# Two mixers of a decoder step whose first products start chunk by chunk inside the norm, without the barrier between

## What was changed

The fence at the end of the norm ahead of both mixers is taken out on PE, ACT and DVE. The cuts of the first two HGRN weight groups move from the head of the mixer into the norm: on ACT between the squares, on DVE ahead of the scaling. The first forget and query products run together, chunk by chunk, each chunk as soon as its bf and rest parts are there. The first latent product likewise waits for one chunk at a time. The two numbers of fences that GpSimd waits for go down by one each.

```diff
@@ -116,7 +116,7 @@
 
 
 
-FFN0_DONE, HGRN_DONE, FFN3_DONE = 2, 4, 9
+FFN0_DONE, HGRN_DONE, FFN3_DONE = 2, 3, 8
 
 
 WS = 24
@@ -791,12 +791,13 @@
                     last = one_tile(bank, buf, k, first + k, hi, bf, rest, start and k == 0, stop and k == n - 1)
                 return last
 
-            def one_tile(bank, buf, k, chunk, hi, bf, rest, start, stop):
-                for w, x in ((WH, hi), (WB, rest), (WL_, bf)):
+            def one_tile(bank, buf, k, chunk, hi, bf, rest, start, stop, weights=None):
+                w_hi, w_bf, w_rest = weights or (WH, WB, WL_)
+                for w, x in ((w_hi, hi), (w_bf, rest), (w_rest, bf)):
                     for hf in range(2):
                         last = pe.matmul(PS[:, bank + hf, 0:HT], w[:, buf, k * P:(k + 1) * P],
                                          x[:, chunk, hf * HT:(hf + 1) * HT],
-                                         start=start and w is WH, stop=stop and w is WL_)
+                                         start=start and w is w_hi, stop=stop and w is w_rest)
                 return last
 
             def product_by_pass(g, bank, buf, n, first, hi, bf, rest, start, stop, weights=None, between=None):
@@ -853,8 +854,6 @@
                         last = pe.matmul(PS[:, hf, 0:HT], ONES, Y[:, c, hf * HT:(hf + 1) * HT],
                                          start=(c == 0), stop=(c == DC - 1))
                 last.then_inc(sums_ready, 1)
-                if s % 3 == 1:
-                    fence()
 
             def post_norm(s):
                 pe.wait_ge(acc_ready, s + 1)
@@ -1014,8 +1013,20 @@
                     else:
                         sums()
 
-                project(0, FORGET, 2)
-                project(0, QUERY, 0)
+                def first_projections():
+
+                    for c in (FORGET, QUERY):
+                        pe.wait_ge(w_bf_ready, hgrn_group(0, c) + 1)
+                        pe.wait_ge(w_rest_ready, hgrn_group(0, c) + 1)
+                    for k in range(DC):
+                        pe.wait_ge(bf_ready, NORM_OF[1] * DC + k + 1)
+                        pe.wait_ge(rest_ready, NORM_OF[1] * DC + k + 1)
+                        for c, bank in ((FORGET, 2), (QUERY, 0)):
+                            last = one_tile(bank, c % 2, k, k, GHH, GHB, GHL, k == 0, k == DC - 1, (GWH, GWB, GWL))
+                            if k == DC - 1:
+                                last.then_inc(part_done, 1)
+
+                first_projections()
                 pe.wait_ge(vec_in, 64)
                 with pe.Fori(0, HG - 1) as h:
                     head(h, True)
@@ -1118,7 +1129,14 @@
 
             def mla():
                 base = LOADS["latent"]
-                for c in range(4):
+                slot = w_ready(pe, base, 0, 0)
+                for k, weights in enumerate(tiles(slot, 0, DC)):
+                    pe.wait_ge(hid_ready, 4 * DC + k + 1)
+                    for hf in range(2):
+                        last = pe.matmul(PS[:, hf, 0:HT], weights, H[:, k, hf * HT:(hf + 1) * HT],
+                                         start=(k == 0), stop=(k == DC - 1))
+                last.then_inc(m_proj, 1)
+                for c in range(1, 4):
                     if c % 2 == 0:
                         slot = w_ready(pe, base, 0, c // 2)
                     product(2 * c, tiles(slot, (c % 2) * DC, DC), rows_of(H, DC)).then_inc(m_proj, 1)
@@ -1343,6 +1361,8 @@
                 for c in range(DC):
                     if ffn and c in (2, 4):
                         cut_of(("up", s))(0, 0, c // 2 - 1)
+                    if s == 1 and c in (2, 4):
+                        hgrn_cut(0, (FORGET, QUERY)[c // 2 - 1])
                     if s:
                         act.wait_ge(x_ready, (s - 1) * DC + c + 1)
                     act.activation(Y[:, c, :], X[:, c, :], ACT.Square).then_inc(pre_sq, 1)
@@ -1356,8 +1376,6 @@
                     if s in NORM_OF:
                         act.drain()
                         act.activation(bf[:, c, :], dst[:, c, :], ACT.Copy).then_inc(bf_ready, 1)
-                if not ffn:
-                    fence()
 
             def post_norm(s):
 
@@ -1409,18 +1427,18 @@
                 staggered(act, stage, cut_of(stage), finish)
                 fence()
 
+            def hgrn_cut(h, c, ahead=0):
+
+                if c in (FORGET, GATE):
+                    w_ready(act, LOADS["hgrn"], h, 2 * ahead + HG_TILES[c][0])
+                cut_group(hgrn_group(h, c) + 4 * ahead, c % 2, hgrn_weights(c), DC * P, GWH, GWB)
+
             def hgrn():
-                def cut(h, c, ahead=0):
-
-                    if c in (FORGET, GATE):
-                        w_ready(act, LOADS["hgrn"], h, 2 * ahead + HG_TILES[c][0])
-                    cut_group(hgrn_group(h, c) + 4 * ahead, c % 2, hgrn_weights(c), DC * P, GWH, GWB)
+                cut = hgrn_cut
 
                 def projected(h, c):
                     act.wait_ge(part_done, hgrn_group(h, c) + 3)
 
-                for c in (FORGET, QUERY):
-                    cut(0, c)
                 act.wait_ge(lb_exp, 1)
                 act.activation(LB, LB, ACT.Exp).then_inc(lb_exp, 1)
 
@@ -1734,6 +1752,9 @@
                 if ffn:
                     for j in range(2):
                         cut_of(("up", s))(0, 0, j)
+                if s == 1:
+                    for c in (FORGET, QUERY):
+                        hgrn_cut(0, c)
                 dst = NORMED if ffn else H
                 dve.wait_ge(root_ready, 2 * s + 1)
                 tt(dst[:, :, NP_:T], X[:, :, NP_:T], bcast(R[:, NP_:T], 1, DC), ALU.mult)
@@ -1822,20 +1841,19 @@
                 dve.reciprocal(e, e)
                 dve.drain()
 
+            def hgrn_cut(h, c, ahead=0):
+
+                dve.wait_ge(w_hi_ready, hgrn_group(h, c) + (4 * ahead + 1))
+                tt(GWL[:, c % 2, :], hgrn_weights(c), GWH[:, c % 2, :].bitcast(F32), ALU.subtract)\
+                    .then_inc(w_rest_ready, 1)
+                if c in (QUERY, VALUE):
+                    dve.drain()
+                    dve.wait_ge(w_bf_ready, hgrn_group(h, c) + (4 * ahead + 1))
+                    dve.sem_inc(w_free, 1)
+
             def hgrn():
-
-                def cut(h, c, ahead=0):
-
-                    dve.wait_ge(w_hi_ready, hgrn_group(h, c) + (4 * ahead + 1))
-                    tt(GWL[:, c % 2, :], hgrn_weights(c), GWH[:, c % 2, :].bitcast(F32), ALU.subtract)\
-                        .then_inc(w_rest_ready, 1)
-                    if c in (QUERY, VALUE):
-                        dve.drain()
-                        dve.wait_ge(w_bf_ready, hgrn_group(h, c) + (4 * ahead + 1))
-                        dve.sem_inc(w_free, 1)
-
-                for c in (FORGET, QUERY):
-                    cut(0, c)
+                cut = hgrn_cut
+
                 dve.wait_ge(vec_in, 64)
                 tt(LMX, LB[:, 0, :], LB[:, 1, :], ALU.max)
                 dve.drain()
```

## What the kernel has to compute

```python
def modulate(x, g, shift, scale):
    return rmsnorm(x, g) * (1 + scale[:, None]) + shift[:, None]
...
        h = modulate(x, P['norm_pre'][layer, 1], mod[:, 1, 0], mod[:, 1, 1])
        if layer % 2 == 0:
            y, hg_s, ssm_s, conv_s = mixer_ab(h, layer, hg_s, ssm_s, conv_s, P)
        else:
            y, ckv, kpe = mixer_mla(h, pos0, past_ckv, past_kpe, P)
...
def mixer_ab(h, layer, hg_s0, ssm_s0, conv_prev, P):
    proj = h @ P['w_in_ab']
    q_a, f_a, i_a, g_a, z_b, xbc, dt_raw = jnp.split(proj, np.cumsum(AB_SIZES)[:-1].tolist(), axis=-1)
    ...
    log_f = jnp.log(lb + (1 - lb) * jax.nn.sigmoid(fr))
    k_a = (1 - lb) * jax.nn.sigmoid(-fr)
...
def mixer_mla(h, pos0, past_ckv, past_kpe, P):
    cq = rmsnorm(h @ P['mla_w_dq'], P['mla_g_q'])
    kv = h @ P['mla_w_dkv']
```

## Baseline

| | us |
|---|---|
| time, median of 3 runs | 3149.97 (3140.21 to 3153.35) |
| the profiled execution: its time | 3146.2 |
| the profiled execution: its span | 3144.4 |
| PE busy | 2903.4 (92%) |
| DVE busy | 1385.3 (44%) |
| ACT busy | 1325.0 (42%) |
| mean granted TensorE clock | 0.949 |

### Profiler output for the unedited kernel

One profiled execution on the slowest core, in us unless ns is written; L12 is line 12 of the kernel. 1 busy time (PEld: TensorE's weight loads), 2 busy tenths in 40 slices (PEclk: granted clock), 3 DMA queues, 4 the chain that ended last, 5 costly groups with the idle time before them and its releaser, 6 DMA issues.

```text
span 3144.4 us, 56333 instructions
## 1 busy us (share of the span) xinstructions
PE 2903.4 (92%) x22503; PEld 2465.3 (78%) x22503; DVE 1385.3 (44%) x2546; ACT 1325.0 (42%) x1798; POOL 40.4 (1%) x74
## 2 busy tenths in 40 slices
PE   5999997999899989899998999998989889899996
PEld 3899876888778867699887899876866557789996
DVE  2444237777655554544424444332124443454433
ACT  2554335555322225555434554332123334465542
POOL 0000000000000000000000000000000000000000
PEclk8999998999899889999999999999999998999998
DMA  6223441222112214222352223431355534322221
GB/s 232 87 101 123 171 153 48 74 72 78 64 57 83 90 57 170 93 103 95 114 189 98 81 93 120 171 132 60 109 161 154 171 98 181 127 81 93 98 93 64
DMA packets 58216, 349.21 MB, mean 111 GB/s; under 512 B 7473, under 2 KB 7810, under 8 KB 28546
## 3 DMA queue, kind: packets, MB, share of 16 engines
q1 hardware_dynamic: 52274, 322.85, 29.2%
q0 software_dynamic: 5840, 24.93, 2.2%
HBM read 335.30 MB, written 12.45 MB: 111 GB/s over the span
## 4 chain that ended last, share of the span: by engine, by line
PE 84%; DVE 8%; ACT 3%; DVEq 2%; issue 2%; DMA 1%; ACTq 0%; SPq 0%; POOL 0%
PE PS L815 53%; PE PS L780 10%; PE PS L829 2%; PE PS L983 2%; PE PS L797 2%; PE PS L1206 1%; PE PS L1188 1%; PE PS L1191 1%; PE PS L1167 1%; PE PS L853 1%; PE PS L948 1%; DMA weight_ring<-in_ada_w 1%; PE PS L1198 1%; DVE arena L2093 1%; PE PS L837 1%
## 5 line engine op out<-in xcount | busy, mean ns | idle before, releaser
L1719 DVE TENSOR_TENSOR w_rest<-weight_ring,w_hi 128x1024 bf16<-128x1024 f32 (+1 forms) x304 | 363.6, 1197 | 871.6 <-ACT w_hi L1370 866.5
L1370 ACT ACTIVATE w_hi<-weight_ring 128x1024 fp32r<-128x1024 f32 (+1 forms) x304 | 315.3, 1037 | 852.5 <-PE PS L815 844.6
L815 PE MATMUL PS<-hid_hi,w_hi 128*128 128x260 f32 x2688 | 363.4, 288 | 2.1 <-ACT w_hi L1370 2.1
L815 PEld LDWEIGHTS PS<-hid_hi,w_hi 128*128 128x128 f32 x2688 | 332.6, 189 | 5.5 <-issue 3.2
L815 PE MATMUL PS<-hid_rest,w_bf 128*128 128x260 bf16 x2688 | 329.7, 275 | 0.0
L815 PE MATMUL PS<-hid_bf,w_rest 128*128 128x260 bf16 x2688 | 327.8, 274 | 0.0
L1371 ACT ACTIVATE w_bf<-weight_ring 128x1024 bf16<-128x1024 f32 (+1 forms) x304 | 309.1, 1017 | 0.0
L815 PEld LDWEIGHTS PS<-hid_bf,w_rest 128*128 128x128 bf16 x2688 | 260.4, 97 | 40.3
L815 PEld LDWEIGHTS PS<-hid_rest,w_bf 128*128 128x128 bf16 x2688 | 247.1, 97 | 43.3
L780 PE MATMUL PS<-hidden,weight_ring 128*128 128x260 f32 x896 | 206.2, 393 | 12.8 <-ACTq L524 8.9
L780 PEld LDWEIGHTS PS<-hidden,weight_ring 128*128 128x128 f32 x896 | 175.5, 197 | 42.3 <-ACTq L524 9.3
(11 more groups left out here) (400 smaller groups left out, 4157.5 us busy)
## 6 DMA issues: line engine op xcount, KB each, us to landing
weight_ring<-in_ffn_gu SPq DMA_DIRECT2D x88, 1024.0 KB, 4.8
ada_chunks<-in_ada_w SPq DMA_DIRECT2D x40, 1536.0 KB, 6.6
weight_ring<-in_ffn_wd SPq DMA_DIRECT2D x32, 1408.0 KB, 5.9
weight_ring<-in_w_hgrn SPq DMA_DIRECT2D x16, 1024.0 KB, 4.8
weight_ring<-in_ada_w SPq DMA_DIRECT2D x8, 1536.0 KB, 8.1
weight_ring<-in_w_ssm SPq DMA_DIRECT2D x8, 1536.0 KB, 6.5
weight_ring<-in_mla_pairs SPq DMA_DIRECT2D x8, 1536.0 KB, 6.5
weight_ring<-in_w_out_ab SPq DMA_DIRECT2D x8, 1024.0 KB, 8.1
```

Of the source, the lines that this page charges most:

```text
L815: last = pe.matmul(PS[:, bank + hf, 0:HT], w[:, buf, k * P:(k + 1) * P], x[:, first + k, hf * HT:(hf + 1) * HT], start=start and w is w_hi ...
L1370: act.activation(hi[:, buf, 0:n], src, ACT.Copy).then_inc(w_hi_ready, 1)
L1719: tt(WL_[:, buf, 0:n], W[:, slot, j * DC * P:j * DC * P + n], WH[:, buf, 0:n].bitcast(F32), ALU.subtract).then_inc(w_rest_ready, 1)
```

## Expected

From the forget product on, a serial chain over the vector and scalar engines was taken to set the time; 6.3 us (HGRN start) plus 5.0 us (latent start) gave 11.3 us off 3150, so 3138.7 us, range 3128 to 3146.

## Measured

| | before | after |
|---|---|---|
| time, median (us) | 3149.20 (18 runs, 3140.21 to 3154.86) | 3137.05 (18 runs, 3129.66 to 3142.72) |
| the profiled execution: its time (us) | 3146.2 | 3142.72 |
| the profiled execution: its span (us) | 3144.4 | 3141.2 |
| mean granted TensorE clock | 0.949 | 0.950 |

The account below looks back on a forecast made before the run.

Parts of the forecast that it names:

- within half a per cent: Whole kernel: the time changes by less than half a per cent, chance 0.75, against 0.2 faster and 0.05 slower.
- the two terms: HGRN start and latent mixer start: forget product read about 6.3 us earlier, first latent product 5.0 us earlier.
- The HGRN term: HGRN start: both products end 2.1 us after the last rest, near 493.4, forget product read about 6.3 us earlier.
- The latent term: Latent mixer start: first product starts near 2132.5, keeps its 9.0 us and ends at 2141.6, 5.0 us saved.
- The feared way out: HGRN norm: late weights or weight cuts delay it up to 6 us, products start cold; no gain, about 3150 us.
- the feared case: HGRN start: the same no-gain case, engine starting cold in the interleaved products, about 3150 us.

## Looking back

### Why the prediction was right, and what it mis-sized

**The main cause.** The kernel became 12.0 us faster (3149.20 to 3137.05 us, ratio 0.9962, interval 0.9954 to 0.9970). In both traces of the changed kernel 11.0 us stand in the two stretches that were changed: 6.9 us from the HGRN norm's scaling to head 0's silu (41.24 to 34.34) and 4.1 us from the latent norm's scaling to the reader of the first product (16.46 to 12.35). Both come from the first product running while the norm still scales its chunks. (The "last rest" below is the bf16 remainder of the norm's last chunk, after which that chunk can be multiplied; the "reader" of a product is the first operation that takes its sum.) With the barrier out and the weights cut early, but the products whole and behind the norm, only 0.24 us of the 6.9 and nothing of the 4.1 remained, and the kernel took 3145.09 us against 3148.16 (interval of the ratio 0.9982 to 1.0000). The forecast was 3138.7 us, 11.3 us less, and "within half a per cent" as the likeliest case. Both held. That the total came within 0.7 us of the forecast is in part luck: the two terms missed in opposite directions (0.6 us too small and 0.9 us too large), and stretches that nobody changed moved by up to 4.2 us in one trace of the changed kernel.

**The path at the HGRN start: right.** The forecast said that a serial chain over the vector and scalar engines sets the time from the forget product on, and that whatever brings it forward is kept. The saving of 6.9 us stood unchanged at the first vector operation on the product (24.20 to 17.29 us after the scaling's start) and at head 0's silu, 17 us further on. That the query product is hidden is shown too: with only the forget product chunk by chunk the query product ended 6.4 us after the last chunk instead of 2.1, and silu came at 34.35 us all the same. The barrier, which the forecast named ahead of the product together with the first weight cut, was nearly free: ACT began that cut 0.08 us after the last rest, and with barrier and late cut both gone PE began 0.10 us after it instead of 1.28.

**The HGRN term: 6.3 forecast, 6.9 measured.** The forecast let the forget product end with the query product, 2.1 us after the last chunk, a lag taken from an FFN's first step. That lag was right for the pair of products: 2.07 us (493.49 to 495.56). But the forget product ends ahead of the query product in the last chunk. It was read 1.41 us after the last rest, so 7.05 us earlier than before. Of this 0.15 us was lost again, because DVE still had the lower bounds of the gates to work out, nine tiny operations that once were hidden behind the product; the last of them begins at 495.60 and the first operation on the product at 495.68. They are now what the chain starts after: with only the forget product chunk by chunk it was read 0.28 us sooner after the last rest, and DVE started on it 2.2 us after the last rest all the same.

**The clock at the HGRN start: part of the gain, not told in the forecast.** In the kernel before, the product began at half clock on the critical path. In the changed kernel that stretch lies in the shadow of the norm. The view of stretches of the changed kernel (length, then busy time with number of instructions for PE, PEld, DVE, ACT and POOL, then PEclk, DMA share and GB/s):

```profile
482.20:484.20 2.00, 1.99 (x9) 1.60 (x10) 1.93 (x4) 1.84 (x4) 0.00 (x0) 0.50 0.00 0
484.20:485.20 1.00, 1.00 (x6) 0.81 (x6) 0.93 (x3) 0.97 (x2) 0.00 (x0) 0.50 0.00 0
486.20:490.00 3.80, 3.80 (x36) 3.29 (x34) 3.58 (x8) 3.27 (x5) 0.00 (x0) 1.00 0.00 0
```

and of the kernel before:

```profile
480.00:492.50 12.50, 0.00 (x0) 0.00 (x0) 10.77 (x20) 10.40 (x16) 0.00 (x0) 0.50 0.00 0
492.50:496.00 3.50, 3.43 (x17) 3.41 (x18) 2.62 (x3) 2.77 (x3) 0.00 (x0) 0.55 0.00 0
496.00:500.00 4.00, 4.00 (x38) 3.54 (x37) 1.40 (x8) 0.47 (x2) 0.00 (x0) 1.00 0.74 260
```

0.50 is 1.2 GHz and 1.00 is 2.4 GHz. PE had been idle for some 18 us before and for 5.3 us in the changed kernel, and both times the product began at 1.2 GHz. In the kernel before this lasted some 3.1 us; by an estimate from that, half of it, 1.6 us, was lost on the way to the reader. In the changed kernel PE falls behind the chunks while slow and catches up by the sixth, as 12 matmuls take 1.4 us at full clock and a chunk comes every 1.72 us. Where it stays slow longer, it does not catch up: in one of two traces of the kernel with only the HGRN mixer changed, half clock lasted to 485, 6 us into the product instead of 3, and silu came 0.85 us later (35.19 instead of 34.34).

**The latent term: 5.0 forecast, 4.1 measured.** The start moved by 4.9 us, nearly as forecast, but the forecast took the product's 9.0 us over unchanged, and it took 9.8 us to its reader. This product is slower than its chunks from the first on, so half clock is not hidden here. It lasted longer, which the stretches show, first in the changed kernel:

```profile
2135.30:2136.30 1.00, 1.00 (x4) 0.80 (x3) 0.28 (x1) 1.00 (x2) 0.00 (x0) 0.50 0.08 16
2136.30:2137.30 1.00, 1.00 (x4) 0.70 (x3) 0.00 (x0) 0.85 (x2) 0.00 (x0) 0.50 0.00 0
2137.30:2138.30 1.00, 1.00 (x6) 0.88 (x5) 0.00 (x0) 0.00 (x0) 0.00 (x0) 0.96 0.00 0
```

and in the kernel before, whose product began at 2137.57:

```profile
2139.50:2140.50 1.00, 1.00 (x4) 0.80 (x3) 0.00 (x0) 0.00 (x0) 0.00 (x0) 0.50 0.00 0
2140.50:2141.50 1.00, 1.00 (x6) 0.81 (x5) 0.00 (x0) 0.00 (x0) 0.00 (x0) 0.80 0.00 0
```

By the 0.96 and the 0.80 that is about 5.0 us at half clock from 2132.36, against about 3.3 us from 2137.57 before. At half clock half of the time is lost, so (5.0 - 3.3) / 2 = 0.85 us; measured are 9.77 - 9.00 = 0.77 us. The length varies: the whole product took its reader to 16.46, 16.47, 16.55 and 17.46 us after the scaling in four traces, the chunked one to 12.32, 12.33, 12.35 and 12.88. The Trainium skill, "TensorE: Matmul & The Clock Gate", section "What's actually happening", says that the number of slow matmuls at a start differs between runs of one kernel. The traces agree: in two traces of the kernel with only the HGRN mixer changed, one and the same program, that product took its reader to 16.55 us and to 17.46 us.

**The feared way out did not come.** The weight cuts were to push back the squares, the norm or both. From the first vector operation of the norm before it to the scaling's start it took 14.99 us in the kernel before and 14.98 us in the changed one, and the last chunk was ready 15.10 us after that start in both; the cuts (2.1 us each on ACT) lay in gaps between pairs of squares. The cold start came, as the feared case said, but in the shadow of the norm.

**What stays open: how the halves share the total.** By their stretches the change in the HGRN mixer is worth 6.9 us and that in the latent mixer 4.1. By their totals they do not add: the kernel with only the HGRN mixer changed was 12.3 us faster than before (8.5 to 16.1), a second time on another occasion 14.2 (10.1 to 18.6), that with only the latent mixer changed 5.7 (2.8 to 8.5), and both together 12.0 (9.4 to 14.5), a second time 14.2 (9.8 to 18.3). So the 4.1 us of the latent mixer are shown in its stretch, but not in the total once the HGRN mixer is changed too: on one chip, the full change was not faster at all than the HGRN change alone (3137.08 against 3135.76 us, 5 runs each). The traces show where the gap is filled: unchanged stretches behind the changed ones vary by several microseconds. Where the clock was read in them, it differed too. The eight HGRN heads took 309.9 to 314.0 us from silu to silu in eight traces, the latent attention behind its first product 579.0 to 587.0 us. At that attention's end the same 32 small matmuls took 7.00 us at clock 0.50 in the changed kernel and 5.25 us in a stretch at 0.82 with the HGRN mixer alone changed, and this end as a whole was 2.8 us shorter in all three traces with only one mixer changed than in the other five. Whether that is tied to the kernel or is chance in eight traces was not settled. Nor was it tried to shift the start alone.

### What to carry to other kernels

If a norm hands over chunks and a serial chain waits for the first product behind it, run that product as the chunks come; the second product taken along was worth nothing. The barrier and the weight cut behind it cost 1.2 us together, nearly all of it the cut, and the missing overlap several times as much. Take the lag behind the last chunk from a place in the trace that already works so, and charge each product with its own place in that lag. Then look at what else the chain's engine must do before it starts: here that took over as soon as the product came early enough. Where the product is faster than its chunks it can also hide the slow clock after an idle stretch; where it is slower, the slow clock stays in the sum.

### What the runs showed of the hardware

A fall of the clock among short idle stretches is worth as much as changes of this size. One period of the HGRN loop takes 42.9 us or 45.0 us in one execution of one kernel. The kernel before, view of stretches right after the silu of a head with a short period (42.93 us from silu to silu):

```profile
608.00:612.00 4.00, 2.47 (x20) 1.73 (x19) 3.09 (x8) 2.85 (x7) 0.00 (x0) 1.00 0.00 0
612.00:616.00 4.00, 3.35 (x28) 3.03 (x27) 4.00 (x11) 4.00 (x5) 0.00 (x0) 1.00 0.00 0
```

and right after the silu of the next head, with a long period (44.97 us):

```profile
651.00:655.00 4.00, 2.47 (x20) 1.75 (x19) 3.16 (x8) 2.85 (x7) 0.00 (x0) 1.00 0.00 0
655.00:660.00 5.00, 5.00 (x29) 4.78 (x29) 5.00 (x11) 4.98 (x6) 0.00 (x0) 0.61 0.00 0
660.00:664.00 4.00, 4.00 (x25) 3.97 (x23) 1.39 (x3) 0.29 (x1) 0.00 (x0) 0.63 0.62 209
```

The same work with the same short gaps (PE idle for 0.83 us at the longest in both) kept 2.4 GHz once and fell to 1.2 GHz the other time. By the 0.61 and the 0.63 it ran there at half clock for some 6.9 us, and the period was 2.0 us longer. With seven such periods, a single profile of this kernel can be off by nearly as much as the change is worth: the two traces of the changed kernel differ by 9.2 us in span, and its 18 executions spread over 13 us. The estimate over many runs and the sum of the changed stretches agreed for the whole change (12.0 and 11.0 us); the difference of two single spans (3.2 us) did not. For the change of the HGRN mixer alone even they did not agree (12.3 us, at least 8.5, against 6.9), so a sum of stretches shows what a change does where it acts, and not what the total will be.
